# Norm sums between the output products, three modulated tiles on GpSimd, and a new order of the routing steps in a two-layer hybrid transformer step

### What is the reference?

```python
def rms_norm(x, g):
    xf = x.astype(jnp.float32)
    y = xf * lax.rsqrt(jnp.mean(xf * xf, axis=-1, keepdims=True) + EPS)
    return (y * g.astype(jnp.float32)).astype(x.dtype)

# end of token_mixer
    out = jnp.sum(gates * proj, axis=2) @ w_out
# trunk_layer
    x = x + g1 * mix
    h = rms_norm(x, n2) * (1 + sc2) + sh2
    x = x + g2 * hier_moe(h, wg, bg, we, be, e_gate, e_up, e_down)

def hier_moe(h, ...):
    glog = (t @ wg + bg)                      # 4 groups
    _, gidx = lax.top_k(glog, 1)
    gp = sum(softmax(glog) * gsel)
    elog = (t @ we + be)                      # 4 x 4 experts
    ev, ei = lax.top_k(elog_g, TOP_K)         # 2 of the 4 in the group
    ew = softmax(ev) * gp
    # every token through its two experts, weighted with ew
```

### Which lines change?

The norm sums of the second norm are made in parts: part k (8 matmuls) stands behind output product k + 2, the last two stand at the end. For this norm the squares go to `hT`, and ScalarE no longer waits for the last output product before it starts them. For the first norm of layer 1 and the final norm the squares go to a slab slot instead of `tmp`. The modulation of tiles 1, 4 and 6 moves from ScalarE to GpSimd. In `route` the row numbers are made before the router's result is waited for, and the softmax weights after the selection.

```diff
+        def squares_at(l, which):
+            if which == 2:
+                return hT
+            return extra[:, 0, 0:KT * T].rearrange("p (k t) -> p k t", k=KT) if l else tmp
...
+        POOL_H2 = (1, 4, 6)
...
@@ route
                 step(V.memset(rt[:, 392 + i:393 + i], float(4 - i)))
+            step(V.tensor_reduce(left, con[:, TRI:TRI + P], AX, ALU.add))
+            for t in range(TT):
+                step(V.tensor_scalar(row0[:, t:t + 1], left, 2.0, float(2 * T + 2 - 2 * P - 2 * P * t), ALU.mult, ALU.add))
             ve.wait_ge(*full(("r", l)))
...
             first_of(w4[6], w4[0], w4[2], w1[1])
+            sel = rt[:, 0:TT * NE].rearrange("p (t g e) -> p t g e", t=TT, g=NG)
+            step(V.tensor_tensor(w4[5], w4[4], w4[6], ALU.add))
+            V.tensor_tensor(sel, w4[1]..., w4[5]..., ALU.mult).then_inc(*signal("sel", l))
+            step(V.tensor_tensor(w16, w4[1]..., w4[6]..., ALU.mult))
+            step(V.tensor_tensor(dests[:, :, :], row0..., rt[:, 340:388]..., ALU.subtract))
             ve.wait_ge(*made("gexp", l))
             step(V.tensor_reduce(w1[4], ge, AX, ALU.add))
             step(V.reciprocal(w1[5], w1[4]))
...
             step(V.tensor_tensor(w1[9], w1[8], ee, ALU.mult))
-            sel = rt[:, 0:TT * NE].rearrange("p (t g e) -> p t g e", t=TT, g=NG)
-            step(V.tensor_tensor(w4[5], w4[4], w4[6], ALU.add))
-            V.tensor_tensor(sel, ...).then_inc(*signal("sel", l))
-            step(V.tensor_reduce(left, con[:, TRI:TRI + P], AX, ALU.add))
-            for t in range(TT):
-                step(V.tensor_scalar(row0[:, t:t + 1], left, ...))
-            step(V.tensor_tensor(w16, ...))
-            step(V.tensor_tensor(dests[:, :, :], ...))
             step(V.memset(idx[:, :], 2 * T))
...
@@ TensorE
+            def norm_part(l, which, ps, k):
+                pe.wait_ge(*made("square", ("x", l, which, k)))
+                for q in range(4):
+                    mm = nc.tensor.matmul(ps[32 * q:32 * q + 32, 0:QUARTER], lhsT=con[:, ONES:ONES + 32],
+                                          rhs=squares_at(l, which)[:, k, q * QUARTER:(q + 1) * QUARTER], start=(k == 0), stop=(k == KT - 1))
+                if k == KT - 1:
+                    mm.then_inc(*fills(("n", l, which)))
...
                     gemm(("out", l, j), ps[:, 0:T], [(w[:, k, :], tmp[:, k, :]) for k in range(KT)])
                     if j % 4 == 3:
                         closes(("out", l, j))
-                norm(l, 2)
+                    if j == 0:
+                        sums, reader = take(("n", l, 2))
+                        if reader:
+                            pe.wait_ge(*reader)
+                    if j >= 2:
+                        norm_part(l, 2, sums, j - 2)
+                norm_part(l, 2, sums, KT - 2)
+                norm_part(l, 2, sums, KT - 1)
                 norm_spread(l, 2)
...
                 for k in range(KT):
-                    pe.wait_ge(*made("h2_ready", (l, k)))
+                    pe.wait_ge(*made("h2_pool" if k in POOL_H2 else "h2_ready", (l, k)))
...
@@ ScalarE
-                    nc.scalar.activation(tmp[:, k, :], xT[:, k, :], ACT.Square).then_inc(*signal("square", ("x", l, which, k)))
+                    nc.scalar.activation(squares_at(l, which)[:, k, :], xT[:, k, :], ACT.Square).then_inc(*signal("square", ("x", l, which, k)))
...
-                sc.wait_ge(*full(("out", l, KT - 1)))
                 squares_x(l, 2)
                 for k in range(KT):
+                    if k in POOL_H2:
+                        continue
                     sc.wait_ge(*made("scaled", (l, k)))
...
@@ GpSimd
+                for k in POOL_H2:
+                    po.wait_ge(*made("scaled", (l, k)))
+                    for g, a, b in GROUPS:
+                        ins = G.tensor_scalar(hT[:, k, a:b], tmp[:, k, a:b], gain[:, 1, k, g:g + 1], mod[:, l, 3 * KT + k, g:g + 1], ALU.mult, ALU.add)
+                    ins.then_inc(*signal("h2_pool", (l, k)))
```

More of the change, by code:

```diff
@@ L510, in route @@
             first_of(w4[6], w4[0], w4[2], w1[1])
+            sel = rt[:, 0:TT * NE].rearrange("p (t g e) -> p t g e", t=TT, g=NG)
+            step(V.tensor_tensor(w4[5], w4[4], w4[6], ALU.add))
+            V.tensor_tensor(sel, w4[1].unsqueeze(3).broadcast_to([P, TT, NG, EG]), w4[5].unsqueeze(2).broadcast_to([P, TT, NG, EG]),
+                            ALU.mult).then_inc(*signal("sel", l))
+            step(V.tensor_tensor(w16, w4[1].unsqueeze(3).broadcast_to([P, TT, NG, EG]), w4[6].unsqueeze(2).broadcast_to([P, TT, NG, EG]), ALU.mult))
+            step(V.tensor_tensor(dests[:, :, :], row0.unsqueeze(2).broadcast_to([P, TT, NE]),
+                                 rt[:, 340:388].rearrange("p (t n) -> p t n", t=TT), ALU.subtract))
             ve.wait_ge(*made("gexp", l))
@@ L519, in route @@
             step(V.tensor_tensor(w1[9], w1[8], ee, ALU.mult))
-            sel = rt[:, 0:TT * NE].rearrange("p (t g e) -> p t g e", t=TT, g=NG)
-            step(V.tensor_tensor(w4[5], w4[4], w4[6], ALU.add))
-            V.tensor_tensor(sel, w4[1].unsqueeze(3).broadcast_to([P, TT, NG, EG]), w4[5].unsqueeze(2).broadcast_to([P, TT, NG, EG]),
-                            ALU.mult).then_inc(*signal("sel", l))
-            step(V.tensor_reduce(left, con[:, TRI:TRI + P], AX, ALU.add))
-            for t in range(TT):
[L527 to L530, removed]
             step(V.memset(idx[:, :], 2 * T))
@@ L997, in norm @@
                 for k in range(KT):
[L998 to L1002, removed]
+                    norm_part(l, which, ps, k)
             def norm_spread(l, which):
```

### Where does the old version spend its time?

How to read it: one execution, slowest core, us unless ns; L and a number is a source line. 1 busy time by engine, 2 the same in 40 slices (tenths; PEclk the granted TensorE clock), 3 DMA queues, 4 the chain that set the end, 5 groups by cost and what they waited for, 6 DMA issues and landing times.

```text
span 1735.3 us, 25338 instructions
## 1 busy us (share of the span) xinstructions
PE 1617.6 (93%) x10042; PEld 918.4 (53%) x10042; DVE 813.2 (47%) x1820; ACT 444.5 (26%) x1030; POOL 254.3 (15%) x334
## 2 busy tenths in 40 slices
PE   5999999999999989999879999999998997999987
PEld 2655655655555545544356565565555554545444
DVE  2455647677665630101245584657775553010104
ACT  2245513322310131111112662232332003111102
POOL 0010107527300000000001001442560000000000
PEclk8999999999999989999989999999999998999999
DMA  9353033161354729999922601412415662699993
GB/s 390 137 204 152 32 120 147 45 248 50 133 222 186 296 80 406 428 428 427 409 86 76 221 2 56 194 50 106 187 50 224 242 247 92 259 414 428 428 427 148
DMA packets 31583, 367.75 MB, mean 212 GB/s; under 512 B 4441, under 2 KB 5849, under 8 KB 8033
## 3 DMA queue, kind: packets, MB, share of 16 engines
q1 hardware_dynamic: 26592, 341.30, 48.3%
q0 software_dynamic: 3104, 12.13, 2.0%
q10 hardware_dynamic: 1760, 12.59, 1.8%
HBM read 358.72 MB, written 15.25 MB: 215 GB/s over the span
## 4 chain that ended last, share of the span: by engine, by line
PE 82%; DMA 8%; DVE 5%; issue 3%; ACT 2%; SPq 0%; DVEq 0%; ACTq 0%
PE bank L990 45%; PE bank L584 11%; PE bank L555 4%; DMA sb_slabs<-in_W 4%; PE bank L613 4%; PE bank L1117 3%; PE bank L1289 2%; DMA sb_arena<-in_W 2%; PE bank L1236 2%; PE bank L1219 1%; DMA sb_arena<-ybuf 1%; PE bank L1056 1%; PE bank L639 1%; PE bank L1369 1%; DVE sb_arena L449 1%
## 5 line engine op out<-in xcount | busy, mean ns | idle before, releaser
L990 PE MATMUL bank<-sb_arena,sb_slabs 128*128 128x384 f32 (+1 forms) x1960 | 663.1, 495 | 5.1 <-ACT sb_arena L1671 5.1
L990 PEld LDWEIGHTS bank<-sb_arena,sb_slabs 128*128 128x128 f32 x1960 | 369.2, 191 | 258.0 <-issue 21.2
L1753 DVE SCALAR_TENSOR_TENSOR sb_arena<-sb_slabs,sb_arena 128x1024 f32<-128x1024 f32 x136 | 166.5, 1224 | 43.5 <-DMA sb_arena<-cond_rows 19.5
L584 PE MATMUL bank<-sb_arena 128*64 128x512 f32 x512 | 115.8, 608 | 5.0 <-DMA sb_arena<-in_W 4.6
L2096 POOL DMA_INDIRECT ybuf<-sb_tmp,sb_idx x12 | 11.9, 992 | 720.7 <-ACT sb_arena L705 720.7
L584 PE MATMUL bank<-sb_slabs,sb_arena 128*64 128x512 f32 x512 | 112.4, 594 | 4.0 <-DMA sb_slabs<-in_W 4.0
L555 PEld LDWEIGHTS bank<-sb_arena 128*128 128x128 f32 x768 | 91.0, 199 | 18.1 <-issue 11.4
L555 PE MATMUL bank<-sb_arena 128*128 128x128 f32 x768 | 94.1, 285 | 6.4 <-DVE sb_arena L757 6.4
L1729 DVE RECIPROCAL sb_arena<-sb_arena 128x384 f32<-128x384 f32 x22 | 56.1, 2550 | 88.1 <-ACT sb_arena L1442 88.1
L444 POOL TENSOR_TENSOR sb_arena<-sb_arena 64x256 f32<-64x256 f32 x84 | 70.3, 837 | 184.9 <-ACT sb_arena L1611 97.8
L1629 ACT ACTIVATE sb_arena<-sb_arena 64x256 f32<-64x256 f32 x168 | 71.0, 423 | 77.8 <-DVE sb_arena L449 70.9
(11 more groups left out here) (231 smaller groups left out, 1789.3 us busy)
## 6 DMA issues: line engine op xcount, KB each, us to landing
sb_slabs<-in_W SPq DMA_DIRECT2D x108, 2048.0 KB, 12.9
sb_arena<-in_W SPq DMA_DIRECT2D x48, 2048.0 KB, 19.0
ybuf<-in_W POOLq DMA_DIRECT2D x6, 1024.0 KB, 8.5
sb_slabs<-in_W SPq DMA_DIRECT2D x6, 1024.0 KB, 8.7
sb_arena<-cond_rows ACTq DMA_DIRECT2D x6, 1024.0 KB, 9.4
sb_arena<-ybuf ACTq DMA_DIRECT2D x6, 1024.0 KB, 16.2
sb_slabs<-in_W SPq DMA_DIRECT2D x2, 1152.0 KB, 9.1
sb_xT<-in_xT SPq DMA_DIRECT2D x1, 1536.0 KB, 11.1
```

Of the source, the lines that this page charges most:

```text
L584: mm = nc.tensor.matmul(ps[half, :], lhsT=hg[:, k, half], rhs=w[i][:, k, :], start=(k == 0), stop=(k == KT - 1))
L990: mm = nc.tensor.matmul(out, lhsT=w, rhs=a, start=(i == 0), stop=(i == n - 1))
L1753: V.scalar_tensor_tensor(cond_scratch(stage), w[:, c, :], 1.0, cond_all(stage)[:, g * D:(g + 1) * D], ALU.mult, ALU.mult, accum_out=mod[:, ...
```

### How long did it take before?

| | |
|---|---|
| median of 3 runs | 1736.24 us (1734.83 to 1736.72) |
| profiled execution, own time | 1737.24 us |
| its span in the trace | 1735.3 us |
| mean granted TensorE clock | 0.971 |
| TensorE matmuls busy | 1617.6 us, 93% of the span |
| VectorE / ScalarE / GpSimd busy | 813.2 / 444.5 / 254.3 us |
| HBM traffic | 358.72 MB read, 215 GB/s over the span |
| chain that ended last | PE 82%, DMA 8%, DVE 5%, issue 3%, ACT 2% |

### What happened to the run time?

Run time stayed within half a per cent, up by 0.25%.

The changed kernel takes 1742.45 us, the median of 20 runs, and the kernel before 1737.18 us over 20 runs beside it. The ratio is 1.0025, with a 95% interval of 1.0014 to 1.0036: slower by 0.25%, about 4.3 us. The ratio leaves out three slow executions (two before, one after); the medians, which hold them, differ by 5.3 us.

The account below looks back on a forecast made before the run. The bound was the chain of TensorE, VectorE and ScalarE waiting in turn between output projection and experts. Norm +3.8, routing -1.6, tiles -0.6 and clock +2.0 gave +3.6 us: 1739.6 us, between 1735 and 1743.5.

Parts of the forecast that it names:

- The standstill: Behind output product 2, TensorE waits for residual 0 and its square: about 3.4 us in layer 0, 2.8 in layer 1.
- The gain at the end of the norm: Between last output product and root, only the last residual, square and part remain: 2.2 us gained per layer.
- The cost of the sums in the stream: Five parts in TensorE's stream before the last product's end, 0.19 us each: about 1.0 us paid back per layer.
- The clock: The stall can halve TensorE's clock: 1.7 us per drop, 0.6 of a drop per layer, +2.0 us.
- Routing: In route, four VectorE steps of about 0.2 us each with gaps move into idle time: -0.8 us per layer.
- The three tiles on GpSimd: Before the router, ScalarE is relieved but half-clock TensorE was itself the limit: -0.3 us per layer.
- The way to a faster kernel that was named: Stalls leave the clock up, tighter norm keeps it for the router, 1.9 us less per layer: about 1734 us; faster 0.08.

### Why was the prediction right in its direction and where it was off?

**The main cause.** The kernel became slower because the first norm sum was put into TensorE's in-order stream behind output product 2, ahead of the moment when its input exists. VectorE works off eight dot products before the first residual, and these begin only when their weights have landed (561.61 us in layer 0, with output product 2 ending at 569.71), so TensorE stood still for 3.46 us in layer 0 and 2.89 us in layer 1, and in layer 1 the next product then took 7.12 us instead of 5.43, as the granted clock was at half for some 3 us of it. Each of the five sums ahead of the last product cost another 0.50 us. Together the stretch of the output products grew by 6.0 and 7.2 us, and all that the rest of the change gained, 7.2 us over both layers, is less. With the sums put back behind the last product and all else kept, the kernel took 1727.37 us, 0.58% below the kernel before (ratio 0.9942, 0.9921 to 0.9962); with only the sums changed it took 1746.32 us, ratio 1.0046; with only VectorE's dots moved out of the way of the first residual it took 1736.93 us, ratio 0.9998.

**The standstill** was forecast as 3.4 and 2.8 us, from the start of the first residual and the end of product 2 in the trace of before. It was 3.46 and 2.89 us. This held.

**The gain at the end of the norm** was forecast as 2.2 us per layer and was 2.39 and 2.22 us. It does not need the sums between the products: with all eight at the end, the root started the same 1.80 us after the last residual's start, because seven sums run while the last residual and square are made. The prediction did not see that the same gain was to be had without the cost.

**The cost of the sums in the stream was mis-sized.** The prediction took 1.53/8 = 0.19 us for each from the final norm, where 64 such matmuls run in a row: 1.0 us per layer. A sum between two products cost 0.50 us (5.66 us from product to product instead of 5.16): 2.5 us per layer, 3.0 us more over both layers. With these five sums in one block behind product 6 the cost was 1.16 us, not 2.5, and the kernel took 1732.78 us, ratio 0.9974. So a block costs 0.33 us once and 0.165 us per sum, and the row that was read, a run of nothing but such matmuls, could show only the second term. The products use the whole array, the sums 32 of its columns at a time. The Trainium skill, page "TensorEngine Tiling (Array Packing)", section "Key Properties", says that changing the tiling mode drains TensorE; the fixed 0.33 us per block agrees with it. No run here separates the drain from other costs of the change between the two kinds of matmul.

**The clock** was put at 0.6 of a drop per layer at 1.7 us each, 2.0 us in all. The profiled execution shows one: none in layer 0 and one in layer 1, worth 1.7 us (7.12 - 5.43), so the size held. The frequency did not show itself so high. With only the sums changed neither layer had a drop, after waits of 3.47 and 2.70 us; with the modulated tiles back on ScalarE there was one, in layer 1 after 2.66 us, and none in layer 0 after 3.48. That makes two drops in six such waits, too few to settle a rate. That the 2.0 us forecast lay near the 1.7 us paid was partly chance.

**Routing** was forecast as -0.8 us per layer and was -0.89 and -0.90 us: the four moved steps run while VectorE waits for the router.

**The three tiles on GpSimd** were forecast as -0.3 us per layer. From the router's products to the first routing step the time changed by +0.27 and -0.52 us. That is the clock: TensorE ran the first products at half clock in each layer, before and after, and for different lengths (granted clock over the stretch 0.77 and 0.78 before, 0.74 and 0.83 after). With the tiles back on ScalarE the same stretch was 0.14 and 0.21 us longer, at a clock lower by 0.01 in each layer, and the kernel took 1745.02 us, ratio 1.0043, with an interval that overlaps that of the changed kernel. No run here shows a gain from the tiles. The reason that was given for a small one, that TensorE at half clock and not ScalarE was the limit, fits the traces: at half clock the two matmuls of a tile take about 1.3 us, and ScalarE modulates one in 0.9.

**What was not forecast.** The spread of the reciprocal ran at full clock for all or most of its time (1.20 and 1.10 us, against 1.99 and 1.62 before), so the stretch from the root to the router's products is 0.79 and 0.52 us shorter. That is not a sure gain of the change: with VectorE's dots moved the spread took 1.44 and 1.92 us again. And from the end of routing to the first expert product it took 0.57 and 0.18 us longer, at a granted clock of 0.65 and 0.68 instead of 0.69.

**The sum** was +3.6 us, 1739.6 us. Measured were a ratio of 1.0025, +4.3 us, and a median of 1742.45 us, within the range of 1735 to 1743.5. In the profiled execution the stretches from the first output product to the first expert product add up to +5.97 us over both layers. From 3.6 to 5.97 it is +3.0 for the sums in the stream, -1.3 for the spread, +0.75 for the way from routing to the experts, +0.35 for the router, and -0.4 for the rest (a norm and routing that gained a little more, one drop of the clock for 1.2). So the direction rests on the standstill, which was read rightly, and the nearness of the total is partly luck: the largest miss, 3.0 us too little for the sums in the stream, was in part made up by clock effects that nobody had forecast and by 1.3 us outside these stretches. The interval of the ratio, 1.0014 to 1.0036, reaches below 0.2%, up to which the prediction counted the time as unchanged (chance 0.45, against 0.47 for slower): between these two the runs hardly decide. The way to a faster kernel that was named, with the clock up for the router, occurred in no trace: the router began at half clock each time. The faster kernel lay elsewhere, in leaving the sums at the end: 1727.37 us.

### What carries over to other kernels?

Before work is put into a gap of an in-order engine, look up when its input exists on the engine that makes it, what that engine does first included: here the early place cost more than the whole gain of the early work. Moving the producer early (the squares) and the consumer early (the sums) are two changes, and only the first paid; seven of the eight sums fitted at the end under a chain that had to run anyway, and there they cost nothing. The cost of a small matmul read from a run of its own kind (0.19 us for eight of them) was far too low for eight placed alone between large ones (0.50 us): where they must stand there, batch them.

### What did the runs show of the hardware?

- A block of 128x32 sums between 128x128 products costs about 0.33 us beside its own 0.165 us per eight matmuls (0.50 us for one part, 1.16 us for five).
- The granted clock does not follow the length of a wait alone. In the changed kernel it stayed at full after 3.46 us of idle TensorE in layer 0 and fell to half after 2.89 us in layer 1 of the same execution. With only the sums changed it stayed at full after 3.47 and 2.70 us; with the tiles on ScalarE it stayed at full after 3.48 and fell after 2.66. Each drop made the product behind it 1.7 us longer. The Trainium skill, page "TensorE: Matmul & The Clock Gate", section "What's actually happening", says that the window by which the clock is set runs freely and is not reset when a kernel starts; the traces agree, as far as waits of like length ended differently.
- GpSimd's tensor_scalar on 128 partitions took 0.98 us for a tile of 128 and 256 columns, with two per-partition scalars; ScalarE took 0.9 us (7.11 us for eight). VectorE's scaling beside it took 3.80 us for eight tiles, as before (3.81): GpSimd did not slow it here. The relief of ScalarE (7.11 to 4.54 us) bought nothing that the runs resolve, as TensorE ran the router's products behind it at half clock.
